# The top-k of the sample tokens on 128 partitions instead of 64

### What does this kernel compute?

```python
def index_scores(qi, wi, ki):
    s = jnp.einsum('bthd,bsd->bths', qi, ki).astype(jnp.float32) * (IDX_DIM ** -0.5)
    return jnp.einsum('bths,bth->bts', jax.nn.relu(s), wi.astype(jnp.float32) * (IDX_HEADS ** -0.5))

def sample_sparse_attention(q, k, v, qi, ki, wi, *, cache_k, cache_v, cache_kidx, page_table, layer):
    ...
    topk = min(TOPK_MAX, L // 4)          # 256
    ki_all = jnp.concatenate([ki_past.astype(ki.dtype), ki], axis=1)
    sc = index_scores(qi, wi, ki_all)     # 8 x 4 tokens, 2052 keys each
    sc = jnp.where((kpos[None, :] <= qpos[:, None])[None], sc, -jnp.inf)
    _, idx = lax.top_k(sc, topk)
    valid = idx <= qpos[None, :, None]
    ...
    return sparse_attend(q, k_sel, v_sel, valid)
```

### What was edited?

Each of the 32 tokens now has four rows, one for each quarter of its keys: 512 past keys, and in the last quarter the 32 new ones besides (544 columns; the other quarters hold a filler there). The weighted sum of the index heads writes its blocks straight to the four quarters of one PSUM bank. The 32 rounds of MAX8 and MATCH_REPLACE8 run on 128 partitions x 544. The four sorted lists of 256 are joined: quarters 0 and 1 with 2 and 3, then eight steps of a merge network on 64 partitions (16 operations) to sort the result again, then those two lists. The equality count, the scan and the mask are made on 128 x 544. As a quarter doesn't know how many equal keys the quarters ahead of it hold, four small matmuls add these up: TensorE does them after the key scores and ahead of the mask's ten matmuls, and VectorE waits for them with its last operations.

```diff
+QK, QW = PAST // 4, PAST // 4 + NSM
...
+    cols["gather"] = row % NSM == tok
+    cols["before"] = row // NSM < np.arange(4)[None, :]
...
-                        mm(out[0:NSM, 0:n], wsel[:, grp, :], rl[:, (i - 1) % 2, 0:n], grp == 0, grp == 1)
+                        mm(out[quarter(kb), 0:n], wsel[:, grp, :], rl[:, (i - 1) % 2, 0:n], grp == 0, grp == 1)
...
+                eng.wait_ge(*pe.after("equal_counts"))
+                ps = use("V")
+                for qu in range(4):
+                    mm(ps[quarter(qu), 0:1], C("gather"), stat[:, 60 + qu:61 + qu])
+                last().then_inc(*pe.up("bankV_full"))
                 eng.wait_ge(*pe.after("sample_mask"))
                 for grp in range(2):
                     for kb in range(5):
                         ps = use("V")
-                        n = 512 if kb < 4 else NSM
-                        mm(ps[:, 0:n], C(f"exp{grp}")[0:NSM, :], sidx[0:NSM, 512 * kb:512 * kb + n])
+                        at, n = (0, QK) if kb < 4 else (QK, NSM)
+                        mm(ps[:, 0:n], C(f"exp{grp}")[quarter(kb), :], mask[quarter(kb), at:at + n])
...
-                for kb in range(5):
-                    n = 512 if kb < 4 else NSM
-                    ps = take()
-                    if kb < 4:
-                        cp(sidx[0:NSM, 512 * kb:512 * kb + n], ps[0:NSM, 0:n]).then_inc(*ve.up("bankV_free"))
-                    else:
-                        tt(sidx[0:NSM, PAST:KEYS], ps[0:NSM, 0:n], C("cs")[0:NSM, :], ALU.add).then_inc(*ve.up("bankV_free"))
+                cp(sidx[:, 0:QK], take()[:, 0:QK]).then_inc(*ve.up("bankV_free"))
+                tt(sidx[quarter(3), QK:QW], take()[quarter(3), 0:NSM], C("cs")[quarter(3), :], ALU.add).then_inc(*ve.up("bankV_free"))
+                cp(left_in[:, :], sidx[:, :]).then_inc(*ve.up("dve_step"))
...
                 for i in range(0, TOPK_S, 8):
-                    nc.vector.max(out=best[0:2 * NSM, i:i + 8], in_=halves[0:2 * NSM, :]).then_inc(*ve.up("dve_step"))
+                    nc.vector.max(out=best[:, i:i + 8], in_=left_in[:, :]).then_inc(*ve.up("dve_step"))
...
-                        nc.vector.match_replace(out=halves[0:2 * NSM, :], in_to_replace=best[0:2 * NSM, i:i + 8],
-                                                   in_values=halves[0:2 * NSM, :], imm_value=TAKEN).then_inc(*ve.up("dve_step"))
+                        nc.vector.match_replace(out=left_in[:, :], in_to_replace=best[:, i:i + 8],
+                                                   in_values=left_in[:, :], imm_value=TAKEN).then_inc(*ve.up("dve_step"))
...
+                for step in range(8):
+                    a_, b_ = (merged[(step + j) % 2][pairs_, :].rearrange("p (g two n) -> p g two n", two=2, n=TOPK_S >> (step + 1)) for j in range(2))
+                    tt(b_[:, :, 0, :], a_[:, :, 0, :], a_[:, :, 1, :], ALU.max).then_inc(*ve.up("dve_step"))
+                    tt(b_[:, :, 1, :], a_[:, :, 0, :], a_[:, :, 1, :], ALU.min).then_inc(*ve.up("dve_step"))
+                    eng.wait_ge(*ve.own())
...
+                nc.vector.tensor_tensor_scan(mask[:, :], equal, equal, 0.0, ALU.add, ALU.max).then_inc(*ve.up("dve_step"))
+                eng.wait_ge(*ve.own())
+                ts(counts, C("before"), mask[:, QW - 1:QW], left, ALU.mult, ALU.subtract).then_inc(*ve.up("dve_step"))
+                ve.mark("equal_counts")
+                ts(left_in[:, :], sidx[:, :], bound, 1.0, ALU.is_gt, ALU.subtract).then_inc(*ve.up("dve_step"))
+                ts(left, take()[:, 0:1], -1.0, None, ALU.mult).then_inc(*ve.up("bankV_free"))
+                eng.wait_ge(*ve.own())
+                stt(mask[:, :], mask[:, :], left, equal, ALU.is_le, ALU.mult).then_inc(*ve.up("dve_step"))
+                eng.wait_ge(*ve.own())
+                tt(mask[:, :], mask[:, :], left_in[:, :], ALU.add).then_inc(*ve.up("dve_step"))
                 ve.mark("sample_mask")
```

More of the change, by code:

```diff
@@ L115, in constants @@
     for g in range(2):
-        cols[f"exp{g}"] = (row < 32) & (row // 4 == 4 * g + col // 32) & (row % 4 == col % 4)
-    cols["cs"] = np.where((row // 4 == tok // 4) & (tok % 4 <= row % 4), 0.0, NEG)
+        cols[f"exp{g}"] = ((row % NSM // 4 == 4 * g + col // 32) & (row % 4 == col % 4)) * np.float32(-NEG)
+    cols["cs"] = np.where((row % NSM // 4 == tok // 4) & (tok % 4 <= row % 4), 0.0, NEG)
+    cols["gather"] = row % NSM == tok
+    cols["before"] = row // NSM < np.arange(4)[None, :]
     cols["bsel"] = (row % NSM) // 4 == np.arange(NB)[None, :]
@@ L255, in build @@
         qi0, qz, wsel = c(NB, 32), c(2, NB, 32), c(2, NSM)
+        pt1_at = c.at
         seenP = c(2, NPR)
-        sidx = c(KEYS)
+        sidx, left_in, mask = c(QW), c(QW), c(QW)
+        c.at = pt1_at + 17 * P
         sc, pt = c(KEYS), c(17, P)
         scg = (sc, tmp[:, 0:KEYS])
-        pt1_at = UC * UX + 2 * 4 * T + 4 * ZX + 4 * T + 2 * T + 2 * T + 4 * T + T + 4 * T + 3 * 256 + NB * 32 + 2 * NB * 32 + 2 * NSM
         ptg = (pt, arena[:, pt1_at:pt1_at + 17 * P].rearrange("p (a b) -> p a b", b=P))
@@ L266, in build @@
         ov = kd[:, :, :].rearrange("p a t -> p (a t)")[:, 0:512].rearrange("p (g b r) -> p g b r", g=2, b=NB)
-        halves = oa[:, :, :].rearrange("p a t -> p (a t)")[:, 0:KEYS // 2]
-        flags_at = UC * UX + 2 * 4 * T + 4 * ZX + 4 * T + 2 * T
-        flags = arena[:, flags_at:flags_at + KEYS]
+        oa_flat = oa[:, :, :].rearrange("p a t -> p (a t)")
         best, best2 = seenP[:, 0, :], seenP[:, 1, :]
+        merged = (oa_flat[:, 0:TOPK_S], oa_flat[:, TOPK_S:2 * TOPK_S])
+        equal = pt[:, :, :].rearrange("p a b -> p (a b)")[:, 0:QW]
         falling_to_rising = lambda ap: bass.AP(ap.tensor, ap.offset + ap.shape[1] - 1, [ap.ap[0], [-1, ap.shape[1]]])
@@ L318, in build @@
         half = lambda hd: slice(HD * (hd % 2), HD * (hd % 2) + HD)
+        quarter = lambda kb: slice(NSM * min(kb, 3), NSM * min(kb, 3) + NSM)
         PAIRS = ((0, 2), (1, 3), (4, 6), (5, 7))
@@ L659, in body @@
                         eng.wait_ge(*pe.after("rl_ready"))
-                        if grp == 0:
+                        if grp == 0 and kb in (0, 4):
                             out = use("V")
-                        mm(out[0:NSM, 0:n], wsel[:, grp, :], rl[:, (i - 1) % 2, 0:n], grp == 0, grp == 1)
-                        if grp == 0:
-                            mark("rl_read")
-                        else:
+                        mm(out[quarter(kb), 0:n], wsel[:, grp, :], rl[:, (i - 1) % 2, 0:n], grp == 0, grp == 1)
+                        if grp == 1 and kb >= 3:
                             last().then_inc(*pe.up("bankV_full"))
-                            mark("rl_read")
+                        mark("rl_read")
                 mark("rl_done")
@@ L1554, in body @@
                         ve.mark("rl_read_v")
-                for kb in range(5):
-                    n = 512 if kb < 4 else NSM
-                    ps = take()
-                    if kb < 4:
-                        cp(sidx[0:NSM, 512 * kb:512 * kb + n], ps[0:NSM, 0:n]).then_inc(*ve.up("bankV_free"))
-                    else:
-                        tt(sidx[0:NSM, PAST:KEYS], ps[0:NSM, 0:n], C("cs")[0:NSM, :], ALU.add).then_inc(*ve.up("bankV_free"))
-                        eng.wait_ge(*ve.own())
+                nc.vector.memset(sidx[:, QK:QW], TAKEN).then_inc(*ve.up("dve_step"))
+                nc.vector.memset(stat[:, 56:64], 0.0).then_inc(*ve.up("dve_step"))
+                cp(sidx[:, 0:QK], take()[:, 0:QK]).then_inc(*ve.up("bankV_free"))
[4 more added lines that the diff above has]
+                eng.wait_ge(*ve.own())
                 def choose(ap, k_, m):
@@ L1601, in body @@
                 ve.mark("prompt_out")
[L1605 to L1608, removed]
+                rows, pairs_ = slice(0, NSM), slice(0, 2 * NSM)
                 for i in range(0, TOPK_S, 8):
-                    nc.vector.max(out=best[0:2 * NSM, i:i + 8], in_=halves[0:2 * NSM, :]).then_inc(*ve.up("dve_step"))
+                    nc.vector.max(out=best[:, i:i + 8], in_=left_in[:, :]).then_inc(*ve.up("dve_step"))
@@ L1615, in body @@
                         eng.wait_ge(*ve.own())
-                cp(best2[rows, :], best[more, :]).then_inc(*ve.up("dve_step"))
+                cp(best2[pairs_, :], best[2 * NSM:4 * NSM, :]).then_inc(*ve.up("dve_step"))
                 eng.wait_ge(*ve.own())
-                tt(best[rows, :], best[rows, :], falling_to_rising(best2[rows, :]), ALU.max).then_inc(*ve.up("dve_step"))
+                tt(merged[0][pairs_, :], best[pairs_, :], falling_to_rising(best2[pairs_, :]), ALU.max).then_inc(*ve.up("dve_step"))
@@ L1619, in body @@
                 eng.wait_ge(*ve.own())
-                bound, left = stat[rows, 56:57], stat[rows, 57:58]
-                nc.vector.tensor_reduce(bound, best[rows, :], AX.X, ALU.min).then_inc(*ve.up("dve_step"))
+                for step in range(8):
[3 more added lines that the diff above has]
+                    eng.wait_ge(*ve.own())
```

(24 more changed lines are left out.)

### What did one profiled run look like?

One profiled execution on the slowest core, in us unless ns is written; L12 is line 12 of the kernel. 1 busy time (PEld: TensorE's weight loads), 2 busy tenths in 40 slices (PEclk: granted clock), 3 DMA queues, 4 the chain that ended last, 5 costly groups with the idle time before them and its releaser, 6 DMA issues. The chain is left out here.

```text
span 2739.0 us, 38182 instructions
## 1 busy us (share of the span) xinstructions
PE 2291.6 (84%) x15208; PEld 1916.8 (70%) x15208; DVE 1477.4 (54%) x1960; ACT 816.2 (30%) x1067; POOL 242.0 (9%) x414
## 2 busy tenths in 40 slices
PE   5998979759569598899889988897594895988997
PEld 5998962414258498899879988523142794988997
DVE  4554552893553655555555545438827526555555
ACT  3333430201121234333443334312001212433334
POOL 1000004243100000000010000133340000000000
PEclk9999985888688599999989999768786976999999
DMA  5443423355200044344444544234460000444443
GB/s 202 173 169 139 163 99 86 121 166 155 62 1 17 18 170 160 133 169 170 171 145 173 179 139 154 88 100 135 126 198 19 1 17 33 185 154 139 164 175 125
DMA packets 119538, 341.85 MB, mean 125 GB/s; under 512 B 18145, under 2 KB 75618, under 8 KB 88002
## 3 DMA queue, kind: packets, MB, share of 16 engines
q1 hardware_dynamic: 98482, 292.56, 30.9%
q0 software_dynamic: 17312, 41.78, 5.1%
q10 hardware_dynamic: 3568, 5.07, 0.5%
HBM read 334.28 MB, written 5.07 MB: 124 GB/s over the span
## 5 line engine op out<-in xcount | busy, mean ns | idle before, releaser
L473 PE MATMUL bank<-arena_r 128*128 128x288 f32 x4176 | 1105.1, 297 | 144.3 <-DVE h_r L1450 70.0
L473 PE MATMUL bank<-arena_r,ring_r 128*128 128x288 f32 (+1 forms) x3472 | 1033.0, 298 | 0.0
L473 PEld LDWEIGHTS bank<-arena_r 128*128 128x128 f32 x4176 | 755.7, 191 | 150.7 <-DVE h_r L1450 73.4
L473 PE MATMUL bank<-h_r,arena_r 128*128 128x288 f32 (+1 forms) x2448 | 731.1, 299 | 0.0
L1445 DVE TENSOR_TENSOR ring_r<-ring,arena_r 128x2048 fp32r<-128x2048 f32 x234 | 529.5, 2288 | 312.4 <-ACT arena_r L1094 290.2
L473 PE MATMUL bank<-arena 128*128 128x128 f32 (+13 forms) x3256 | 596.7, 380 | 80.4 <-DMA arena<-in_k 25.3
L473 PEld LDWEIGHTS bank<-arena_r,ring_r 128*128 128x128 f32 (+1 forms) x3472 | 662.0, 191 | 0.0
L473 PEld LDWEIGHTS bank<-arena 128*32 128x32 f32 (+8 forms) x3256 | 306.2, 167 | 364.5 <-issue 155.5
L1094 ACT ACTIVATE arena_r<-ring 128x2048 fp32r<-128x2048 f32 x234 | 444.3, 1910 | 378.2 <-PE bank L473 377.2
L473 PEld LDWEIGHTS bank<-h_r,arena_r 128*128 128x128 f32 (+1 forms) x2448 | 468.5, 191 | 0.7
L1475 DVE TENSOR_TENSOR arena<-bank,arena 128x288 f32<-128x288 f32 x88 | 40.2, 457 | 272.2 <-PE bank L473 272.2
(11 more groups left out here) (269 smaller groups left out, 1644.9 us busy)
## 6 DMA issues: line engine op xcount, KB each, us to landing
ring<-in_w SPq DMA_DIRECT2D x240, 1024.0 KB, 4.9
arena<-in_k SPq DMA_DIRECT2D x128, 128.0 KB, 3.6
arena<-in_k POOLq DMA_DIRECT2D x128, 128.0 KB, 3.5
arena<-in_v SPq DMA_DIRECT2D x128, 128.0 KB, 3.2
arena<-in_v POOLq DMA_DIRECT2D x128, 128.0 KB, 3.3
arena<-in_ki POOLq DMA_DIRECT2D x128, 32.0 KB, 2.0
arena<-in_ki SPq DMA_DIRECT2D x128, 32.0 KB, 2.0
arena<-in_s POOLq DMA_DIRECT2D x2, 1024.0 KB, 5.2
```

The costliest lines, as they stand in the source:

```text
L473: state["last"] = nc.tensor.matmul(out, lhsT, rhs, start=start, stop=stop, skip_group_check=True)
```

### What were the times without the change?

| what | value |
|---|---|
| time, median of 3 runs | 2745.8 us (2741.73 to 2746.02) |
| the profiled execution: its time, its span | 2740.7 us, 2739.0 us |
| busy: TensorE matmul / weight load / VectorE / ScalarE / GpSimd | 84% / 70% / 54% / 30% / 9% of the span |
| MAX8 of the sample (line 1610) | 64 times, 79.1 us |
| MATCH_REPLACE8 of the sample (line 1613) | 62 times, 75.5 us |
| granted clock of TensorE over the span | 0.876 of full speed |

### What was predicted before the run?

TensorE's wait for VectorE's mask was taken as the bound, with TensorE's key scores bounding the stage after the change. 2745.8 - 45.6 (waits) - 13 (clock) + 2 (copies and fills) made 2689 us, range 2677 to 2702.

### Faster or slower?

The edit saved 2.3% of the run time.

| | before | after |
|---|---|---|
| median | 2744.84 us (2741.73 to 2746.02, 4 runs) | 2682.38 us (2679.24 to 2683.71, 4 runs) |
| ratio | | 0.9768, 95% interval 0.9755 to 0.9781 |
| the profiled execution: time, span | 2740.7, 2739.0 us | 2681.78, 2680.1 us |
| last key score to first mask matmul, layers 1 and 2 | 26.55, 24.15 us | 2.04, 2.05 us |
| first mask matmul to first value matmul, layers 1 and 2 | 22.08, 22.08 us | 15.82, 15.81 us |

A forecast was written before the change was run, and what follows sets the result against it.

The forecast's parts named there:

- second gain: Mask's ten matmuls, 14.71 us before: mostly full clock without the long wait, 5 to 8 us a layer less, 13 together.
- VectorE bounds the stage: Changed stage: TensorE waits 26.55 and 24.15 us for VectorE's mask after the key scores; 45.6 us gained together.
- A pass costs columns, not elements: Top-k rounds: MAX8 about 1.03 ns a column whatever the partitions, 0.73 us on 544; some 32 us go over 32 rounds.
- That a pass might cost elements, the rival that was named: Top-k passes: 128x544 would take 1.29 us and save nothing; end about 2757 us with the network; slower had 0.02.
- The rest of VectorE's gain becomes idle time, as TensorE's key scores bound the stage then: Before the small matmuls: VectorE ready about 36 us earlier, near 577 us; beyond the shrunken waits this is idle time.
- VectorE would pace the stretch: Mask matmuls after the wait: most of that stretch at full speed with VectorE pacing it, within the 13 us gain.
- 2 us lost to the copies ahead of the prompt's selection: Before the prompt's selection: the scores' copies and fills add about 1 us a layer, 2 us in the sum.

### Why was the prediction right in its time, and wrong in its second gain?

- **VectorE bounds the stage.** Right, and the main cause of the 62.5 us: TensorE waited 26.55 and 24.15 us for the mask after its last key score, and waits 2.04 and 2.05 us now, 46.6 us less; 45.6 were forecast. The 32 rounds of top-k (MAX8 and MATCH_REPLACE8) now run on 128 rows of 544 columns instead of 64 of 1040, and VectorE is no longer last. With 25 more such rounds put behind them the gaps came back (26.26 and 26.27 us) and the kernel took 2735.75 us.
- **A pass costs columns, not elements.** Right: MAX8 on 128x544 took 729 ns where a line through 128x256 and 64x1040 gave 0.73 us. The Trainium skill says in "VectorE: DVE Perf Modes", section "Why `tensor_reduce` can't reduce along partition axis", that the engine streams along the free dimension and that each partition is a lane of its own. By that rule the partitions are free, and the trace agrees: twice as many of them took 729 ns on 544 columns, against 1237 ns on 1040.
- **That a pass might cost elements, the rival that was named.** It had 2757 us, which is not the sum of its own terms as far as they are given: 63 passes of 1.29 instead of 1.24 us (3.6 us) and 8 us for the network make 11.6 us a layer, some 23 in two layers and about 2769 us. The 729 ns of MAX8 rule it out either way.
- **The rest of VectorE's gain becomes idle time, as TensorE's key scores bound the stage then.** Right, its size a little low: VectorE had all but its last three operations behind it at 569.9 us in layer 1 (577 forecast; 1.7 us of the difference are an earlier start of the prompt's selection), and then sat idle 14.6 us. Seven more rounds shortened that idle time to 4.0 us and left TensorE's wait at 1.92 us.
- **The second gain, put down to the clock.** This step failed. Forecast were 13 us, because without the long wait the mask's matmuls would run at full speed for most of the stretch from the first of them to the first value matmul. The stretch did shrink by 12.5 us over both layers (22.08 to 15.82 and 15.81 us), but that the sizes agree is luck: the granted clock fell to 0.50 by 590 us, less than 4 us into the 15.82. What makes it short, at the lower clock too, is that the four quarters of the mask lie on four groups of 32 partitions, and TensorE multiplies from these side by side: the first eight of their twenty instructions took 1.14 us, and 4.00 us when all were put on partitions 0 to 31. At the lower clock, with the wait put back, it was 2.09 against 7.19 us. That VectorE would pace the stretch came true, but because of this: it ran from 587.57 to 597.67 us with hardly a gap, where before it had waited for TensorE between its additions. The two causes overlap. With all mask matmuls on partitions 0 to 31 (the first quarter's mask taken for all four) and no wait, the stretch took 18.89 and 19.92 us: the earlier mask with its clock is worth 3.2 and 2.2 us alone, 5.4 in all and not 13. With the wait put back and the row groups kept it took 16.76 us in both layers: the row groups are worth 5.3 us a layer alone. The diff showed them, as it reads `mask[quarter(kb), ...]`; the prediction has no term for them.
- **2 us lost to the copies ahead of the prompt's selection.** Too large: from the start of VectorE's copy of the last 512 columns of scores to the first MAX8 of the prompt it took 1.60 and 1.73 us in the two layers, and 1.17 in both before, so 1.0 us went there.

So the forecast of 2689 us came near the measured 2682.38 with one of its two mechanisms wrong: the wait that went was reasoned right, and the 13 us were right by luck.

### What carries over to other kernels?

Where an engine waits for a chain of vector operations on few partitions, fold the free axis onto the idle partitions and price each operation by its columns, as MAX8 went here (729 ns on 128x544, 1237 ns on 64x1040); then look for what the next bound is, as gain beyond it is idle time. Once the mask lay on four blocks of 32 partitions, matmuls that contract over one block each, with a PSUM bank for each, ran side by side (eight instructions in 1.14 us, 4.00 us from one block): look at what a new layout does to TensorE too, not only to the engine for which it was made. And a low granted clock next to a slow row is no proof that the clock alone made it slow: put the matmuls alone back into their old place and see.

### What did the runs show of the hardware?

Side by side, from four groups of 32 partitions, the first eight matmul instructions of 32x512 (f32, two to a matmul) took 1.14 us at the full clock and 2.09 us at the lower one; from one group they took 4.00 us, most of it at the full clock, and 7.19 us at the lower one. Their records overlap: sixteen of 868 ns each on average kept TensorE busy for 4.5 us from four groups, and sixteen of 856 ns for 11.2 us from one. The Trainium skill states in "TensorEngine Tiling (Array Packing)", section "Key Properties", that tiles of the array work independently and that different tiles can load weights and multiply in parallel; the trace agrees, with 1.14 us. In the section "Gotcha 1: PSUM Pressure" it says that different row tiles write to different banks, and here each quarter had a bank of its own.

A stage that the change doesn't touch varies by itself. The key scores of layer 1, whose blocks come by DMA, ended between 584.27 and 590.52 us in the traces of the changed kernel and of the four made from it, though TensorE runs the same instructions up to there. And from the copy of the attention's result to the root of the output's variance it took 222.0 and 221.6 us in the two layers before, and 226.5 and 221.6 after, with the same instructions. Windows at its end in layers 1 and 2 of the changed kernel (columns as above):

```profile
832.00:847.00 15.00, 14.39 (x164) 13.47 (x161) 6.66 (x15) 1.35 (x3) 1.23 (x2) 0.72 0.01 2
...
877.00:897.80 20.80, 15.35 (x32) 6.19 (x32) 13.93 (x21) 1.20 (x2) 0.00 (x0) 0.53 0.00 0
```

```profile
2165.00:2180.00 15.00, 14.39 (x170) 13.58 (x172) 6.66 (x15) 1.30 (x3) 1.23 (x2) 0.77 0.01 1
...
2210.00:2226.00 16.00, 11.99 (x30) 4.68 (x26) 11.45 (x18) 1.16 (x1) 0.00 (x0) 0.66 0.00 0
```

In the longer case the granted clock falls earlier in a busy stretch and is back later (0.72 against 0.77, 0.53 against 0.66). That the clock is the cause was not tested. Some 5 us of one execution are decided there, so differences of that size between single traces shouldn't be put down to an edit elsewhere.
